# Weaving three mixer branches of a hybrid decoder layer into one instruction order

## The chip, the cores and the metric

The kernel runs on the 8 cores of one Trainium2 chip, with the same program on each core and other data. The metric is the device time in microseconds of the slowest core. No core waits for another: core c takes prompt sequence c and 16 of the 128 decode sequences.

## What is computed

One decoder layer on 2048 prompt tokens and 16 × 8 decode tokens per core, model width 1024:

- RMSNorm, then one input projection to 2560 columns, split into u (256), q, f, i, g (512 each) and qx (256).
- **Pooling branch**: trailing means of u over windows of 2, 4, 8 and 16 tokens, minus the token, then a small map per group.
- **HGRN branch**: a gated linear recurrence with 4 heads of 128 × 128 state. Per chunk of 128 tokens: `o = mask(q k^T) v + q S`, then `S = decay * (S + k^T v)`, with the cumulated gates folded into q and k; a norm per head and a silu gate follow.
- **Attention branch**: 4 heads of width 64 on 256 memory tokens, softmax without a maximum.
- The three results are concatenated (256 + 512 + 256), projected out and added to the residual; then RMSNorm, a gated ConvFFN (width 2816, causal convolution of width 3), a residual add and a last norm.

The decode tokens do the same with their own recurrent states, pooling and convolution histories, and cached memory keys and values.

## The kernel before, in words

**Order of the work.** `do_tile` (line 351) does one tile of tokens through the whole layer. It is called four times with 512 prompt tokens (tiles 0 to 3, lines 795 to 798), then once with the 128 decode tokens (the sample tile, line 857). All five run one after another.

**How the order is set.** Nothing plans it: each call of `S.op` (line 75) appends one instruction to the queue of its engine, and each engine works its queue strictly in that order. `deps` (line 53) puts a semaphore wait ahead of an instruction for each buffer that it reads or writes and that another instruction still holds. So the order of the Python calls is the order on each engine. A wait at the head of a queue holds all that is queued behind it on that engine.

**PSUM.** `PS()` (line 156) hands out the 8 banks in rotation. Who writes a bank waits for the last reader of that bank.

**Stages of one tile.** Input projection (lines 363 to 394), pooling (403 to 457), HGRN (460 to 579), attention (583 to 647), output projection (650 to 657), norm (659), up-projection with convolution (669 to 708), down-projection (732 to 742), last norm (744 to 753). Pooling, HGRN and attention are called here the mix stage. Within it, in program order:

- Pooling, for two channel halves c: a ladder of shifted adds (lines 421, 422, 434, 436) and mean-minus-token steps (`comb`, line 427) on VectorE, one matmul and one ScalarE eviction (line 447).
- HGRN, elementwise part, per head h: `stA` (1 - f and the log gate on ScalarE, lines 468 and 470), `stB` (cumulative scan on VectorE, line 476), `stC` (two exponentials on ScalarE, lines 482 and 483), `stD` (scaled q, scaled k and the end decay on VectorE, lines 489 to 494). The buffers K1, A and E2 exist twice, so `stA(h+2)` waits for `stD(h)`. Line 496 writes out the order of these calls by hand.
- HGRN, chunk part: for each of the 4 chunks of 128 tokens four transposes of the scaled k (line 503) and an eviction (505); then per chunk the scores (512), the mask (514), the output matmuls (521), their eviction (523), the state product (526), the state add and decay (527, 528) and a bf16 copy of the state (529), on which the next chunk's output matmuls wait.
- HGRN, norm part, per head: square (573), a matmul with ones (575), Ln and Exp (576, 577), two VectorE products into the mixer result `mixT` (578, 579).
- Attention, for each pair of heads `pr`: four score matmuls of 64 rows (592) with an Exp each (593) into `PTa`, eight matmuls of 128 rows × 64 columns for values and sums (600, 604), a VectorE reciprocal (607) and a product (608).

**The sample tile** differs in the mix stage: `kstep` steps a generator (`pre2`, line 835) that transposes 8 groups of cached keys as their loads land, each group's transposes also releasing the next load; the recurrent state exists 16 times, so the output takes 4 × (1 + 16) small matmuls (lines 535, 538) and the state update 16 rounds of one matmul and three VectorE instructions (`stV`, `stU`, lines 547 to 559); attention has 128 score matmuls of 64 rows × 8 columns (622) and 256 matmuls of 128 × 64 with 8 columns (636, 641).

**Weights** come through a ring of 4 slots (`wneed`, line 229), loaded three blocks ahead on the GpSimd DMA queue; in tile 0 they come as f32 from the inputs and are written back as bf16 by the SyncE queue for the later tiles. The tokens of the next tile are loaded over `GS` and `osb` (line 668) on the SyncE queue, once the HGRN norm part has read them.

Of the kernel before, what the change touches and what calls it, by code (L numbers as in the profile page):

```python
# [8 lines left out]
ALU = mybir.AluOpType  # L9
# [123 lines left out]
def build():  # L133
# [14 lines left out]
    with ExitStack() as es:  # L148
# [7 lines left out]
        def PS():  # L156
            i = S.psn % 8
            S.psn += 1
# [98 lines left out]
        try:  # L257
# [93 lines left out]
            def do_tile(B, t0, first, sample, X):  # L351
# [51 lines left out]
                pA, pB, dsb = B['pA'], B['pB'], B['d']  # L403
                for c in range(2):
                    kstep(1)
                    if sample:
                        Xv = X['xp'][:, c, :, :]
                        L = 23
                        sl = lambda buf, n: buf[:, 0:16 * n].rearrange("p (b n) -> p b n", b=16)
                        xs = lambda a, b_: Xv[:, :, a:b_]  # L410
                        xkey = 'xp'
                    else:
                        u = B['u']
                        if first and c == 0:
                            S.op('dve', lambda e: e.memset(u[:, :, 0:15], 0.0), writes=['u'])
                        L = 15 + T
                        sl = lambda buf, n: buf[:, 0:n]
                        xs = lambda a, b_, c=c: u[:, c, a:b_]
                        xkey = 'u'
                    sv = lambda buf, n, a, b_: (sl(buf, n)[:, :, a:b_] if sample else sl(buf, n)[:, a:b_])  # L420
                    S.op('dve', lambda e: e.tensor_tensor(out=sl(pA, L - 1), in0=xs(1, L), in1=xs(0, L - 1), op=ALU.add), reads=[xkey], writes=['pA'])
                    S.op('dve', lambda e: e.tensor_tensor(out=sl(pB, L - 3), in0=sv(pA, L - 1, 2, L - 1), in1=sv(pA, L - 1, 0, L - 3), op=ALU.add), reads=['pA'], writes=['pB'])
                    uview = xs(15, L)
                    dv = dsb[:, c, :].rearrange("p (b t) -> p b t", t=8) if sample else dsb[:, c, :]

                    def comb(plo, phi, buf, n, off, wsel, dv=dv, uview=uview):
                        S.op('dve', lambda e: e.scalar_tensor_tensor(out=dv[plo:phi], in0=sv(buf, n, off, off + (8 if sample else T))[plo:phi], scalar=invw[plo:phi, c:c + 1],
                                                                      in1=uview[plo:phi], op0=ALU.mult, op1=ALU.subtract),
                             reads=[wsel, xkey, 'cst'], writes=['d'])
                    if c == 0:  # L430
                        comb(0, 64, pA, L - 1, 14, 'pA')
                        comb(64, 128, pB, L - 3, 12, 'pB')
                    else:
                        S.op('dve', lambda e: e.tensor_tensor(out=sl(pA, L - 7), in0=sv(pB, L - 3, 4, L - 3), in1=sv(pB, L - 3, 0, L - 7), op=ALU.add), reads=['pB'], writes=['pA'])
                        comb(0, 64, pA, L - 7, 8, 'pA')
# [479 lines left out]
```

How the kernel before makes its waits and increments, by code:

```python
    def _wait(s, eng, key, val):  # L45
        if key == eng and (eng in ('pe', 'sp') or not SAME_ENGINE_SYNC):
            return
        if s.seen[eng].get(key, 0) >= val:
            return
        s.seen[eng][key] = val
        s.E[eng].wait_ge(s._semh(key), val)
# [23 lines left out]
    def op(s, eng, fn, reads=(), writes=(), inc=True):  # L75
        psr = [b for b in reads if isinstance(b, tuple) and b[0] == 'ps']
        if psr:
            reads = [b for b in reads if b not in psr]
            writes = list(writes) + psr
        s.deps(eng, reads, writes)
        ins = fn(s.E[eng])
        if inc:
            s.cnt[eng] += 1
            ins.then_inc(s.sem[eng], 1)
            tok = (eng, s.cnt[eng])
        else:
            tok = (eng, s.cnt[eng] + 1)
        s._record(tok, reads, writes)
        return ins
# [1 line left out]
    def dma(s, eng, chan, out, in_, reads=(), writes=(), **kw):  # L91
        s.deps(eng, reads, writes)
        if chan not in s.dsem:
            s.dsem[chan] = [s.es.enter_context(s.nc.semaphore('d_' + chan)), 0]
        ins = s.E[eng].dma_start(out=out, in_=in_, **kw)
        s.dsem[chan][1] += 16
        ins.then_inc(s.dsem[chan][0], 16)
        s._record((chan, s.dsem[chan][1]), reads, writes)
```

## Time and profile before

| | us |
|---|---|
| time, median of 2 runs (1388.86 to 1391.58) | 1390.22 |
| the profiled execution, its own time | 1390.43 |
| its span on the slowest core (core 6) | 1389.4 |
| spans of the other cores | 1365.3 to 1388.1 |
| input projection ends to output projection starts, tile 2 | 659.96 to 725.39 |
| the same in the sample tile | 1197.44 to 1302.14 |

The span runs from the first to the last instruction of the slowest core; the time has about 1 us around it. Times in the rows below are us from the start of the span. PE is TensorE's matmuls, PEld its weight loads, DVE VectorE, ACT ScalarE, POOL GpSimd, SP SyncE. The granted clock of TensorE is 0.5 at 1.2 GHz and 1.0 at 2.4 GHz.

### The profile page before, as it was taken

The numbers are of one execution on the slowest core, as the hardware profiler recorded it, in microseconds if no ns is written. First come the engines' busy times: TensorE is split into PE (matmuls) and PEld (weight loads), VectorE is DVE, ScalarE is ACT, GpSimd is POOL, SyncE is SP. The second block draws the span as 40 slices with busy tenths as digits, with TensorE's granted clock in tenths as the row PEclk, the third lists the DMA queues.
The fourth block names the chain that finished last, engine by engine and source line by source line (L and its number), as shares of the span: only waits on it lengthen the run. The fifth ranks groups of instructions, "written<-read, shape, count | busy, mean of one in ns | idle before, by whom it ended". The sixth has DMA issues, their size and how long they took to land.

```text
span 1389.4 us, 17408 instructions; the slowest of 8 cores (1365.3 to 1389.4 us)
## 1 busy us (share of the span) xinstructions
PE 905.7 (65%) x5823; PEld 529.9 (38%) x5823; DVE 587.4 (42%) x1100; ACT 516.1 (37%) x863; POOL 91.4 (7%) x141
## 2 busy tenths in 40 slices
PE   2292479777934699699237996963679793333565
PEld 1152134236622244385213435732234382321454
DVE  1135435432253455423543553344445522128154
ACT  2335344340344344513533444335254402241142
POOL 1010011110000000000000000000000000210010
PEclk9595579889975799899557998985689996655577
DMA  7996368999831234327011452450024426991474
GB/s 127 244 171 105 122 121 141 186 196 206 294 130 35 86 100 154 125 92 273 31 61 61 152 182 76 141 223 8 31 91 152 167 75 193 243 141 55 146 264 148
DMA packets 94887, 192.82 MB, mean 139 GB/s; under 512 B 12023, under 2 KB 72070, under 8 KB 80688
## 3 DMA queue, kind: packets, MB, share of 16 engines
q0 software_dynamic: 72064, 130.59, 39.8%
q1 hardware_dynamic: 22736, 61.12, 12.7%
q8 instruction: 48, 0.79, 0.2%
q14 instruction: 39, 0.32, 0.1%
HBM read 184.53 MB, written 39.18 MB: 161 GB/s over the span
## 4 chain that ended last, share of the span: by engine, by line
PE 47%; DVE 15%; DMA 14%; ACT 14%; issue 8%; DVEq 1%; ACTq 0%; POOL 0%; SPq 0%; POOLq 0%
PE ps L252 42%; DMA sb_ring<-w_up 4%; DMA sb_ring<-w_dn 3%; DMA sb_kst<-ck 2%; DVE sb_mT L703 2%; DVE sb_hT L320 2%; ACT sb_QSall L684 2%; DVE sb_QSall L686 2%; ACT sb_PTa L593 1%; DMA sb_xres<-x_tok 1%; ACT sb_THall L683 1%; DVE sb_A_sb L476 1%; ACT sb_K L468 1%; ACT sb_THall L470 1%; DVE sb_R_sb L607 1%
## 5 line engine op out<-in xcount | busy, mean ns | idle before, releaser
L252 PE MATMUL ps<-sb_hT,sb_ring 128*128 128x512 bf16 (+2 forms) x2416 | 480.8, 362 | 59.2 <-DMA sb_ring<-w_up 19.2
L252 PEld LDWEIGHTS ps<-sb_hT,sb_ring 128*128 128x128 bf16 x2416 | 227.3, 103 | 307.6 <-issue 100.6
L252 PE MATMUL ps<-sb_ring,sb_mT 128*128 128x256 bf16 x1496 | 172.3, 279 | 33.6 <-ACT sb_hb L307 26.1
L252 PEld LDWEIGHTS ps<-sb_ring,sb_mT 128*128 128x128 bf16 x1496 | 149.4, 100 | 56.5 <-issue 35.7
L683 ACT ACTIVATE sb_THall<-ps 128x512 f32<-128x512 f32 x88 | 52.6, 598 | 212.4 <-DVE sb_THall L682 143.5
L95 POOL DMA_DIRECT2D sb_ring<-wscr x88 | 46.6, 530 | 945.4 <-PE ps L252 877.6
L686 DVE SCALAR_TENSOR_TENSOR sb_QSall<-sb_THall,sb_prm,sb_QSall 128x512 f32<-128x512 f32 x88 | 66.1, 751 | 56.3 <-ACT sb_QSall L684 56.3
L738 DVE TENSOR_TENSOR sb_xres<-ps,sb_xres 128x256 f32<-128x256 f32 x68 | 28.8, 424 | 139.7 <-PE ps L252 139.3
L252 PE MATMUL ps<-sb_ring,sb_mixT 128*128 128x512 bf16 x272 | 72.3, 435 | 21.2 <-DVE sb_mixT L608 18.2
L307 ACT ACTIVATE sb_hb<-sb_xres 128x1024 bf16<-128x1024 f32 x24 | 25.4, 1056 | 140.5 <-DVE sb_xres L656 104.5
L318 PE MATMUL ps<-sb_idb,sb_hb 128*128 128x128 bf16 x288 | 30.7, 275 | 63.9 <-ACT sb_hb L313 58.6
L684 ACT ACTIVATE sb_QSall<-ps,sb_prm 128x512 f32<-128x512 f32 x88 | 68.4, 777 | 8.8 <-ACT sb_THall L683 0.7
L688 DVE SCALAR_TENSOR_TENSOR sb_QSall<-sb_THall,sb_prm,sb_QSall 128x512 f32<-128x512 f32 x88 | 66.1, 751 | 9.5 <-DVE sb_QSall L686 0.5
L320 DVE TENSOR_TENSOR sb_hT<-ps,sb_prm 128x1024 bf16<-128x1024 bf16 x36 | 44.1, 1224 | 60.4 <-PE ps L318 55.8
L703 DVE TENSOR_TENSOR sb_mT<-ps,sb_QSall 128x512 bf16<-128x512 f32 (+1 forms) x110 | 66.4, 604 | 4.2 <-ACT sb_QSall L702 3.0
L702 ACT ACTIVATE sb_QSall<-sb_QSall 128x512 f32<-128x512 f32 (+1 forms) x110 | 61.1, 555 | 6.0 <-DVE sb_QSall L688 5.1
L685 DVE COPY sb_carry<-sb_THall 128x2 f32<-128x2 f32 x88 | 14.9, 169 | 112.5 <-ACT sb_THall L683 112.5
L745 ACT ACTIVATE sb_hb<-sb_xres 128x1024 bf16<-128x1024 f32 x17 | 18.0, 1057 | 111.4 <-DVE sb_xres L738 111.4
L503 PE MATMUL ps<-sb_idb,sb_kAT 128*128 128x128 bf16 x68 | 8.0, 308 | 77.6 <-DVE sb_eAe L494 74.4
L252 PEld LDWEIGHTS ps<-sb_ring,sb_mixT 128*128 128x128 bf16 x272 | 29.4, 109 | 64.5 <-issue 41.0
L394 DVE CAST sb_vtk<-ps 128x256 bf16<-128x256 f32 x34 | 14.4, 424 | 88.1 <-PE ps L252 87.9
L318 PEld LDWEIGHTS ps<-sb_idb,sb_hb 128*128 128x128 bf16 x288 | 24.0, 123 | 71.5 <-issue 71.4
(172 smaller groups left out, 962.8 us busy)
## 6 DMA issues: line engine op xcount, KB each, us to landing
sb_ring<-wscr POOLq DMA_DIRECT2D x72, 1024.0 KB, 5.5
sb_ring<-wscr POOLq DMA_DIRECT2D x16, 1408.0 KB, 6.6
wscr<-sb_ring SPq DMA_DIRECT2D x18, 1024.0 KB, 7.1
sb_ring<-w_up POOLq DMA_DIRECT2D x22, 512.0 KB, 8.1
sb_xres<-x_tok SPq DMA_DIRECT2D x17, 512.0 KB, 11.9
y_tok<-sb_xres SPq DMA_DIRECT2D x17, 512.0 KB, 4.9
sb_ring<-w_dn POOLq DMA_DIRECT2D x4, 1408.0 KB, 38.6
wscr<-sb_ring SPq DMA_DIRECT2D x4, 1408.0 KB, 11.6
```

The lines of the kernel that those rows point to most:

```text
L95: ins = s.E[eng].dma_start(out=out, in_=in_, **kw)
L252: S.op('pe', lambda e, l=l, r=r, i=i: e.matmul(out_ap, lhsT=l, rhs=r, start=(i == 0), stop=(i == n - 1)), reads=reads, writes=[pskey], inc ...
L307: S.op('act', lambda e, i_=i_, src=src: e.activation(out=hbs[i_ % 2][:], in_=src, func=AF.Square, accum_out=stat[:, i_:i_ + 1]), reads=rd, ...
L318: S.op('pe', lambda e, kk=kk, hb=hb, pb=pb: e.transpose(out=pb[:, kk * 128:(kk + 1) * 128], in_=hb[:, kk * 128:(kk + 1) * 128], identity=i ...
L320: S.op('dve', lambda e, col0=col0, pb=pb: e.tensor_tensor(out=dstT[:, :, col0:col0 + 128], in0=pb.rearrange("p (k n) -> p k n", k=8), in1= ...
L683: S.op('act', lambda e, asb=asb, pa=pa: e.activation(out=asb[:, 2:2 + T], in_=pa[:, 0:T], func=AF.Copy), reads=[ka], writes=[ak_])
L684: S.op('act', lambda e, pa=pa, j=j, cbuf=cbuf: e.activation(out=cbuf, in_=pa[:, 0:T], func=AF.Identity, scale=cw(2, j), bias=cb(j)), reads ...
L686: S.op('dve', lambda e, asb=asb, j=j, cbuf=cbuf: e.scalar_tensor_tensor(out=cbuf, in0=asb[:, 1:1 + T], scalar=cw(1, j), in1=cbuf, op0=ALU. ...
L688: S.op('dve', lambda e, asb=asb, j=j, cbuf=cbuf: e.scalar_tensor_tensor(out=cbuf, in0=asb[:, 0:T], scalar=cw(0, j), in1=cbuf, op0=ALU.mult ...
L702: S.op('act', lambda e: e.activation(out=gbuf, in_=cbuf, func=AF.Gelu_apprx_tanh), reads=[ck_], writes=[gk_])
L703: S.op('dve', lambda e: e.tensor_tensor(out=mT[:, j, 0:T], in0=pb_[:, 0:T], in1=gbuf, op=ALU.mult), reads=[kb, gk_], writes=['mT%d' % j] + ...
L738: S.op('dve', lambda e, p=p, sub=sub, q=q: e.tensor_tensor(out=xres[:, sub, q * 256:(q + 1) * 256], in0=p[:, 0:256], in1=xres[:, sub, q * ...
```

## The change

Pooling, HGRN and attention become three generators that yield between instructions. A loop takes one step of each in turn (HGRN first, then pooling, then attention) until all have ended; the instructions themselves stay. One call of `next` is called a round below. `PS(n)` now skips banks whose readers have not been appended yet (n is the count of readers). Attention and pooling take their scratch from `hb0` and `hb1` where they shared `R` and `t1` with HGRN. In the sample tile attention idles for 24 rounds and then finishes the key transposes.

```diff
+        s.ps_open = {}
...
+            for b in psr:
+                s.ps_open[b[1]] -= 1
+                if s.ps_open[b[1]] <= 0:
+                    del s.ps_open[b[1]]
...
-        def PS():
-            i = S.psn % 8
-            S.psn += 1
+        def PS(n=1):
+            for _ in range(8):
+                i = S.psn % 8
+                S.psn += 1
+                if i not in S.ps_open:
+                    break
+            else:
+                raise RuntimeError('no free PSUM bank')
+            S.ps_open[i] = n
             return psb[i], ('ps', i)
...
+                def g_pool():
...
+                        yield
+                        S.op('dve', lambda e: e.tensor_tensor(out=sl(pA, L - 1), in0=xs(1, L), in1=xs(0, L - 1), op=ALU.add), reads=[xkey], writes=['pA'])
+                        yield
+                        S.op('dve', lambda e: e.tensor_tensor(out=sl(pB, L - 3), in0=sv(pA, L - 1, 2, L - 1), in1=sv(pA, L - 1, 0, L - 3), op=ALU.add), reads=['pA'], writes=['pB'])
...
+                def g_hgrn():
...
-                stA(0); stB(0); kstep(); stA(1); stC(0); stB(1); kstep(); stD(0); stA(2); stC(1); stB(2); kstep(); stD(1); stA(3); stC(2); stB(3); kstep(); stD(2); stC(3); stD(3)
-                kstep(8)
+                    stA(0)
+                    yield
+                    stB(0)
+                    yield
+                    kstep()
+                    stA(1)
+                    yield
+                    stC(0)
+                    yield
...
+                    kstep(8)
+                    for cc in range(nsub):
+                        yield
+                        p, k = PS()
+                        pb = p[:].bitcast(BF16)
+                        for h in range(4):
+                            yield
+                            S.op('pe', lambda e, h=h, cc=cc, pb=pb: e.transpose(out=pb[:, h * 128:(h + 1) * 128], in_=kAT[:, h, cc * 128:(cc + 1) * 128], identity=idb[:]),
...
+                                for bq in range(16):
+                                    yield
+                                    S.op('pe', lambda e, h=h, bq=bq: e.matmul(pO[:, h * 128 + bq * 8:h * 128 + bq * 8 + 8], lhsT=S0b[:, bq, h, :], rhs=qAT[:, h, bq * 8:bq * 8 + 8],
...
+                def g_attn():
+                    qxT = B['qxT']
+                    Ra = G['hbs'][1][:].bitcast(F32); Rb = G['hbs'][0][:].bitcast(F32)
                     if sample:
+                        for _ in range(24):
+                            yield
+                        kstep(8)
...
+                                for mc in range(2):
+                                    yield
+                                    p, k = PS()
+                                    yield
+                                    mmg(p[:, 0:T], k, [(KT[rows, pr, mc * 128:(mc + 1) * 128], qxT[rows, pr, :])], ['KT', 'qxT'])
+                                    yield
+                                    S.op('act', lambda e, p=p, hh=hh, mc=mc: e.activation(out=PTa[:, hh, mc, :], in_=p[:, 0:T], func=AF.Exp, scale=0.125), reads=[k], writes=['PTa'])
+                            yield
+                            pO, kO = PS()
+                            yield
+                            pD, kD = PS()
...
+                            yield
+                            S.op('dve', lambda e, pD=pD: e.reciprocal(out=Ra[:, 0:T], in_=pD[:, 0:T]), reads=[kD], writes=['hb1'])
+                            yield
+                            S.op('dve', lambda e, pO=pO, pr=pr: e.tensor_tensor(out=mixT[:, 6 + pr, 0:T], in0=pO[:, 0:T], in1=Ra[:, 0:T], op=ALU.mult), reads=[kO, 'hb1'], writes=['mixT'])
...
+                gens = [g_hgrn(), g_pool(), g_attn()]
+                while gens:
+                    for g_ in list(gens):
+                        try:
+                            next(g_)
+                        except StopIteration:
+                            gens.remove(g_)
...
-                        pa, ka = PS()
+                        pa, ka = PS(2)
...
-                p, k = PS()
+                p, k = PS(2)
```

## Rows read from the trace of the kernel before

**Rows 1.** Page, section 4: the chain that ended last, by engine.

```profile
PE 47%; DVE 15%; DMA 14%; ACT 14%; issue 8%; DVEq 1%; ACTq 0%; POOL 0%; SPq 0%; POOLq 0%
```

**Rows 2.** Stretches of tile 2: length, PE PEld DVE ACT POOL busy, clock, DMA share, GB/s.

```profile
659.96:681.40 21.44, 0.38 (x1) 0.12 (x2) 12.56 (x20) 14.01 (x20) 0.53 (x1) 0.57 0.15 49
...
713.00:725.40 12.40, 3.97 (x21) 1.30 (x22) 8.20 (x5) 3.34 (x6) 0.00 (x0) 0.64 0.37 128
```

**Rows 3.** Chain that ended last, tile 2: start, length, what.

```profile
663.56 0.71 ACT sb_K L468
...
681.41 1.86 PE ps L503 x16
...
686.31 0.69 DVE sb_Sf L527
...
720.99 3.37 DVE sb_R_sb L607
...
725.39 16.81 PE ps L252 x64
```

**Rows 4.** Timeline of tile 2: start, length, engine, line, instruction, idle before.

```profile
653.27 0.70 DVE L421 TENSOR_TENSOR sb_pA<-sb_u_sb 128x526 f32<-128x526 f32 x1
...
659.83 0.60 ACT L387 ACTIVATE sb_qxT<-ps 128x512 bf16<-128x512 f32 x1 [1.13 <-PE ps L252]
...
662.36 0.18 DVE L457 COPY sb_u_sb<-sb_u_sb 128x30 f32<-128x30 f32 x1
...
666.55 1.23 DVE L476 TENSOR_TENSOR_SCAN sb_A_sb<-sb_cm,sb_THall 128x512 f32<-128x512 f32 x1 [4.01 <-ACT sb_THall L470]
...
712.35 0.75 DVE L579 SCALAR_TENSOR_TENSOR sb_mixT<-sb_t,sb_prm,sb_GS 128x512 bf16<-128x512 f32 x1
```

**Rows 5.** Groups by line, 659.96 to 725.39: count, busy, mean ns, idle before.

```profile
L607 DVE RECIPROCAL sb_R_sb<-ps 128x512 f32<-128x512 f32 x2 | 6.7, 3358 | 3.7 <-PE ps L604 3.7
L476 DVE TENSOR_TENSOR_SCAN sb_A_sb<-sb_cm,sb_THall 128x512 f32<-128x512 f32 x4 | 4.9, 1224 | 8.2 <-ACT sb_THall L470 8.2
L593 ACT ACTIVATE sb_PTa<-ps 128x512 bf16<-128x512 f32 x8 | 4.8, 595 | 3.6 <-PE ps L252 2.7
...
L489 DVE TENSOR_TENSOR sb_qAT<-sb_QSall,sb_A_sb 128x512 bf16<-128x512 f32 x4 | 2.8, 693 | 0.3 <-ACT sb_A_sb L483 0.3
```

**Rows 6.** Timeline of TensorE where the tile shape of matmuls changes.

```profile
709.29 0.58 PE L252 MATMUL ps<-sb_osq,sb_onesb 128*128 128x512 bf16 x1 [2.17 <-ACT sb_osq L573]
709.81 1.04 PE L252 MATMUL ps<-sb_qxT,sb_KT 64*128 64x512 bf16 x4
714.24 1.07 PE L600 MATMUL ps<-sb_PTa,sb_Vb 128*64 128x512 bf16 x4 [3.40 <-ACT sb_PTa L593]
...
1282.63 0.26 PE L252 MATMUL ps<-sb_osq,sb_onesb 128*128 128x128 bf16 x1 [1.21 <-ACT sb_osq L573]
1282.83 1.87 PE L622 MATMUL ps<-sb_qxT,sb_KTs 64*128 64x8 bf16 x128
```

**Rows 7.** Chain that ended last, sample tile.

```profile
1245.71 0.26 PE ps L535
...
1248.56 0.70 DVE sb_S0f L556
...
1279.56 0.29 DVE sb_t L578
...
1286.05 0.28 PE ps L636 x4
...
1293.21 3.71 issue
...
1302.14 6.50 PE ps L252 x16
```

**Rows 8.** Line 538: durations in ns, least, median, most.

```profile
L538 PE MATMUL ps<-sb_qAT,sb_S0b x64: 166/168/214, 1245.8 to 1247.8; 128*128 128x8 bf16 x64
```

**Rows 9.** Chain that ended last, tile 0.

```profile
229.10 10.33 DMA sb_ring<-w_up
```

More of the change, by code:

```diff
@@ L448, in do_tile @@
-                if not sample:
-                    u = B['u']
-                    if X.get('last'):
-                        for c in range(2):
-                            p, k = PS()
-                            S.op('pe', lambda e, p=p, c=c: e.transpose(out=p[0:15, c * 128:(c + 1) * 128], in_=u[:, c, T:T + 15], identity=ident), reads=['u', 'cst'], writes=[k])
-                            S.op('dve', lambda e, p=p, c=c: e.tensor_copy(out=X['ppo'][0:15, c * 128:(c + 1) * 128], in_=p[0:15, c * 128:(c + 1) * 128]), reads=[k], writes=['ppo'])
-                        S.dma('sp', 'o_pp', o_pool_p[:, :], X['ppo'][0:15, :], reads=['ppo'])
-                    else:
-                        S.op('dve', lambda e: e.tensor_copy(out=u[:, :, 0:15], in_=u[:, :, T:T + 15]), reads=['u'], writes=['u'])
@@ L496, in do_tile @@
-                stA(0); stB(0); kstep(); stA(1); stC(0); stB(1); kstep(); stD(0); stA(2); stC(1); stB(2); kstep(); stD(1); stA(3); stC(2); stB(3); kstep(); stD(2); stC(3); stD(3)
-                kstep(8)
-                chk('hgrn_ew')
-                for cc in range(nsub):
-                    p, k = PS()
-                    pb = p[:].bitcast(BF16)
-                    for h in range(4):
-                        S.op('pe', lambda e, h=h, cc=cc, pb=pb: e.transpose(out=pb[:, h * 128:(h + 1) * 128], in_=kAT[:, h, cc * 128:(cc + 1) * 128], identity=idb[:]),
-                             reads=['kAT', 'idb'], writes=[k], inc=(h == 3))
-                    S.op('act', lambda e, cc=cc, pb=pb: e.activation(out=B['kAk'][:, cc, :], in_=pb[:, 0:512], func=AF.Copy), reads=[k], writes=['kAk'])
@@ L568, in do_tile @@
-                if (not sample) and X.get('last'):
-                    S.dma('sp', 'o_hp', o_hgrn_p.rearrange("h d v -> d h v"), X['Sf'][:], reads=['Sf'])
-                chk('hgrn')
-                osq, R, t1 = B['osq'], B['R'], B['t1']
-                for h in range(4):
-                    S.op('act', lambda e, h=h: e.activation(out=osq[:], in_=osb[:, h, :], func=AF.Square), reads=['osb'], writes=['osq'])
-                    p, k = PS()
-                    mmg(p[:, 0:T], k, [(onesb[:], osq[:])], ['onesb', 'osq'])
-                    S.op('act', lambda e, p=p: e.activation(out=R[:], in_=p[:, 0:T], func=AF.Ln, scale=1.0 / 128, bias=epsc), reads=[k, 'small'], writes=['R'])
-                    S.op('act', lambda e: e.activation(out=R[:], in_=R[:], func=AF.Exp, scale=-0.5), reads=['R'], writes=['R'])
-                    S.op('dve', lambda e, h=h: e.tensor_tensor(out=t1[:], in0=osb[:, h, :], in1=R[:], op=ALU.mult), reads=['osb', 'R'], writes=['t1'])
-                    S.op('dve', lambda e, h=h: e.scalar_tensor_tensor(out=mixT[:, 2 + h, 0:T], in0=t1[:], scalar=onorm(h), in1=GS[:, h, :], op0=ALU.mult, op1=ALU.mult),
-                         reads=['t1', 'GS%d' % h, 'prm'], writes=['mixT'])
@@ L765, in build @@
             for sub in range(2):
-                p, k = PS()
+                p, k = PS(2)
                 mmg(p[:, :], k, [(memT[:, kk, sub * 128:(sub + 1) * 128], w8(wkv)[:, kk, :]) for kk in range(8)], ['hT', wk])
```

493 lines of the change are left out of this document (296 added, 197 removed).

## The prediction, made blind

> **What bounds the kernel now.** I read the page's chain first: TensorE has 47% of it, VectorE, ScalarE and DMA some 14 to 15% each [rows 1], so no engine alone sets the end; each stage has its own limit. Then the stretches of tile 2, for the mix stage, which is what the change touches. It lasts from 659.96 to 725.39, 65.4 us; in its first 21.4 us TensorE is busy for 0.38 us, and in its last 12.4 us for 3.97 us, at a granted clock of 0.5 to 0.64 [rows 2]. So it is a chain of dependences, not a full engine. The chain itself names the links [rows 3]: ScalarE's gates start at 663.56, the transposes of the scaled k at 681.41, the first state add at 686.31, and attention's second reciprocal, 3.37 us, at 720.99; the output projection starts at 725.39. The timeline gives the rest [rows 4]: ScalarE ends the input projection's evictions at 660.43, pooling's VectorE work runs from 653.27 to 662.54, its first part under the last matmuls of the input projection, and HGRN's last product ends at 713.10. Attention thus holds the end alone for 725.39 - 713.10 = 12.3 us, and pooling delays the gates by 663.56 - 660.43 = 3.1 us. Four prompt tiles have this pattern; I work out tile 2. In the sample tile the chain goes through the small output matmuls (1245.71), a state update bound by VectorE (1248.56 to 1279.56), then attention (1286.05 to 1302.14) [rows 7].
>
> **What moves in a prompt tile.** No instruction is added or removed; the rounds decide. HGRN takes 149 steps, pooling 18, attention 49. So all of attention is appended ahead of HGRN's first state add (round 59), and none of it lies beside the long chunk and norm parts behind it. Those, from the first state add to the last product, take 713.10 - 686.31 = 26.8 us [rows 3, 4], and stay as they are. What counts is how much later that first state add comes. Step by step, in the new order:
>
> 1. Elementwise part (rounds 1 to 16). ScalarE's gates start at 660.4 rather than 663.56. But the first scan (round 2) is now ahead of pooling on VectorE, so pooling loses its cover under the input projection: the scan waits for the first log gate, which put it at 666.55, 3.0 behind the gates [rows 3, 4], and now at 663.4. From there VectorE has four scans of 1.22, four times scaled q, scaled k and decay (two instructions of 0.69 and a short one, overlapping: about 1.4) and ten pooling instructions of 0.7, most with a gap of 0.1 [rows 4, 5]: 4.9 + 5.6 + 7.5 = 18.0, to 681.4. About 0.9 is lost where the first scaled q waits for exponentials. The last scaled k is done at 682.3; before it was at 681.3. Cost: +1.0.
>
> 2. First head pair. TensorE's order is now value matmul, transpose, value matmul, transpose. This costs twice. In the trace the eight value matmuls run as two overlapping streams, four in 1.07 us at a clock of 0.5 [rows 6], where 512 columns at 1.2 GHz are 0.43 each; interleaved with full-width transposes they run singly. And a change of tile shape has a price: the 64-row matmul starts 0.52 behind the start of a full one of 512 columns, and 0.20 behind one of 128 columns (0.107 at 1.2 GHz) [rows 6], so about 0.1 past the columns. Nine such turns, five value matmuls at 0.53 and four transposes at 0.21 with the three matmuls ahead of them: 4.25 us until the sums are ready, at 686.55.
>
> 3. Reciprocal and product, 3.36 + 0.69 + waits of 0.15 = 4.2 [rows 5], to 690.75. Banks hold what is next: counting the rotation, the third score matmul of the second pair gets the bank of the first pair's output, so it waits for that product, and HGRN's transposes are queued behind it on TensorE.
>
> 4. Score matmul 0.6, Exp 0.6, eviction of a transpose 0.6 (the same size), Exp 0.6, waits: 2.7, to 693.45. Then the second eight value matmuls, with the four score matmuls of HGRN's first chunk between them, as in step 2: 3.85, to 697.3.
>
> 5. The mask (one instruction of 0.7, as the products of [rows 5], and its wait), the second reciprocal and its product, which stand ahead of the state add on VectorE: 5.2, to 702.5.
>
> So the first state add moves from 686.31 to 702.5, and the end from 725.39 to 702.5 + 26.8 + 0.2 = 729.5: **+4.1 us**. Attention's 12.3 us go and 16.2 come. Without any price for the turns, and with the value matmuls still in two streams, steps 2 and 4 shrink by 2.3 and 1.65, and the tile comes to about +0.2. I take 4.1, as the rows show both the turns and the streams. Downwards I allow -3 (a wait that I placed too late), upwards +6.
>
> Tile 0 has eight small corrections and a memset more, which shift pooling by five rounds: four of its 0.7 instructions leave step 1 and five of under half that length enter, so about -1.7: +2.4. Behind it, loads of w_up hold the chain from 229.10 on [rows 9]; they are released by ring slots and shift with the tile. The next tile's tokens are now loaded during the output projection, 12 us later, with two write-backs queued behind them on SyncE, ahead of that stretch; I put that at 0 and keep +4 in the range, the order of half a load of 10.33. In the other tiles the same loads have 100 us.
>
> Prompt tiles: 3 × 4.1 + 2.4 = **+14.7**.
>
> **The sample tile.** The key groups land as before, their transposes stay in order, so the elementwise part ends with them, and the queue of GpSimd's loads keeps its order. Behind that, TensorE's queue alternates one small HGRN output matmul (full tile, 8 columns) with one attention score matmul (64 rows, 8 columns), 68 pairs, before the first state update matmul (round 102). Before, the same 68 took 1245.71 to 1248.01, 2.3 us (the update's VectorE part starts at 1248.56 [rows 7]), as they share a shape; the 128 score matmuls took 1.87 us [rows 6]. Now each one turns the shape: by step 2's 0.1 past the columns, 0.11 each, 0.22 a pair, 15.0 in all: +12.7. From below, without a price, the 68 score matmuls add 1 us; from above, if each waits for the whole duration of the one ahead, 0.166 [rows 8], a pair is 0.33 and the sum +20. I take the middle, which is the row nearest to it. The state update then goes as before (three VectorE instructions a round hide two score matmuls), and at its end 1.1 of the 1.87 us of score matmuls no longer stand on the chain, while the value matmuls still come last. They hold an idle stretch of 3.71 us of no shown cause [rows 7]; it may shrink, which I leave to the range. Sample tile: **+11.6**.
>
> The Trainium skill speaks against this change too: TensorEngine Tiling (Array Packing), section Tiling Modes, says that changing the tiling mode, other than the tile, drains the engine. The trace agrees for the turn from full to 64 rows (0.52 and 0.20 us); no row shows the turn back. By the rule both turns cost, as I took it; by the rows alone the turn back could be free, and the sum would be about half, +13, or 1403.
>
> **Edits at no cost.** Skipping banks is done when the program is built; 6 to 7 banks left in rotation suffice for pairs of writer and reader. The scratch in `hb0` and `hb1` was last used by the norm ahead of the input projection, 60 us earlier. `PS(2)` in the up-projection changes nothing, as the rotation there did not wrap within a pair.
>
> **Sum.** 14.7 + 11.6 = +26.3 on the profiled execution's 1390.43: 1416.7, so 1417. It stands 0.2 over the median of 1390.22, which I neglect.
>
> **Rivals.**
> - *A: turns are free.* The array overlaps tiles of different shape, as it does two of one shape. For it: the streams of [rows 6]. Against it: 0.52 and 0.20 there. Then 3 × 0.2 - 1.5 in the prompt tiles and +1 - 1.1 in the sample tile: about -1, 1389. The change moves attention without gaining, since what it removes at the end of a tile comes back ahead of the state add. Not slower.
> - *B: attention hides.* If the reciprocals run while TensorE transposes and nothing queues behind them, the first state add stays within 3 us of 686.31, and each prompt tile gains 12.3 - 3 = 9: 4 × 9 = 37 and a few us in the sample tile, 1350. For it: VectorE is busy for 12.6 of the first 21.4 us [rows 2]. Against it: two reciprocals and products of 4.2 each stand ahead of the state add in VectorE's strict order.
> - *C: turns cost whole durations.* The sample tile by its upper bound (+20 - 1.1) and the prompt tiles at +6: 19 + 24 = 43, 1433.
>
> **Chances.** Forecast 0.58, A 0.22, B 0.08, C 0.12. About 2%, 27.8 us, is what a measurement of this kernel can tell from no change, so slower begins at 1418. The forecast spreads about ±8 and lies 1 us below that line: slightly under half of it, 0.26, goes to slower, with C 0.38; faster has B's 0.08; the rest, 0.54, is within. The range runs from A's 1389 less 3 to C's 1433: 1386 to 1433; the likeliest case's own range is 1409 to 1425.
>
> **What would show it.** Right: in tile 2 of the changed kernel the first state add comes some 42 us behind the gates' start rather than 23; score matmul three of the second pair waits for a VectorE product; the stretch of line-538 matmuls lasts some 15 us; mix stages last some 69.5 us. Wrong: 68 pairs done within 4 us, value matmuls still in two streams among transposes, or a state add that starts before the second reciprocal.

## The result

The changed kernel takes 1416.39 us, median of 11 runs, beside 1391.65 for the kernel before (10 runs): the ratio is 1.016, with a 95% interval from 1.0124 to 1.0197. The medians are of all runs, while the ratio leaves out executions that ran some per cent slower than the rest of the same kernel, so it is not the quotient of the two. It means 22 us more (17 to 27), within 2%. The forecast was 1417. The profiled execution of the changed kernel took 1430.83 (span 1429.8), 14 us over its median; the surplus lies in the loads of w_up in tile 0, treated below, so the comparison goes stage by stage.

I call mix stage what lies between the end of the last eviction of the input projection (`qxT`, line 398) and the first matmul of the output projection, and take the median of the eight cores in the profiled execution. All times in us:

| kernel | tile 0 | tile 1 | tile 2 | tile 3 | sample | sum | whole, median | ratio (95%) |
|---|---|---|---|---|---|---|---|---|
| before | 66.9 | 66.1 | 65.0 | 65.1 | 102.9 | 366.0 | 1391.65 | 1 |
| changed | 69.8 | 69.9 | 69.0 | 71.0 | 112.7 | 392.4 | 1416.39 | 1.016 (1.0124 to 1.0197) |

The five stages grow by 2.9, 3.8, 4.0, 5.9 and 9.8: 26.4, where the prediction had 26.3. The stretches behind them, from the first matmul of the output projection to the first of the down-projection, give back 0.8 and 2.3 in tiles 2 and 3 (122.3 to 121.5, 122.2 to 119.9). How far such figures repeat can be read from the experiments below: where the edit leaves a stage as it is, the prompt tiles come out within 0.5 us of this row, and the sample tile between 112.0 and 113.3.

**Tile 2.** It stands 25.91 later in the new trace (the eviction of line 398 at 685.74, of line 387 at 659.83 [rows 4]). First the page's chain by engine, then the stretches ahead of and behind the first state add (columns as in [rows 2]):

```profile
PE 47%; DMA 16%; DVE 16%; ACT 11%; issue 8%; DVEq 0%; ACTq 0%; POOL 0%; SPq 0%; POOLq 0%
```

```profile
686.34:728.26 41.92, 17.21 (x62) 5.49 (x62) 25.41 (x32) 20.31 (x32) 0.37 (x1) 0.59 0.07 25
728.26:755.30 27.04, 7.50 (x48) 4.90 (x49) 13.08 (x20) 11.65 (x19) 0.00 (x0) 0.53 0.06 20
```

The shares of the chain hardly move [rows 1], and in neither stretch is an engine full: the stage is still a chain of dependences. The second stretch is the old one, 27.04 beside 26.8 from state add to last product. What was added is all in the first: 41.92, where it was 686.31 - 660.43 = 25.9 [rows 3, 4], so 16.0 came there for the 12.3 of attention alone that went at the end. TensorE's timeline shows why:

```profile
708.57 0.63 PE L711 MATMUL ps<-sb_PTa,sb_onesb 128*64 128x512 bf16 x1
709.14 0.29 PE L572 MATMUL ps<-sb_idb,sb_kAT 128*128 128x128 bf16 x1
709.35 0.64 PE L711 MATMUL ps<-sb_PTa,sb_onesb 128*64 128x512 bf16 x1
709.92 0.29 PE L572 MATMUL ps<-sb_idb,sb_kAT 128*128 128x128 bf16 x1
...
714.44 0.50 PE L572 MATMUL ps<-sb_idb,sb_kAT 128*128 128x128 bf16 x3
717.25 0.58 PE L263 MATMUL ps<-sb_qxT,sb_KT 64*128 64x512 bf16 x1 [2.31 <-DVE sb_mixT L717]
```

Behind the first three value matmuls, a matmul of 512 columns and a transpose now alternate one by one: start to start 0.57 and 0.21, where the columns at 1.2 GHz are 0.43 and 0.11. In [rows 6] four value matmuls, running as two streams, took 1.07. The last line is the bank: the third score matmul of the second pair starts when the first pair's product has read the bank that it is given, after 2.31 us in which the transposes queued behind it stand too. On VectorE:

```profile
712.88 3.36 DVE L715 RECIPROCAL sb_hb<-ps 128x512 f32<-128x512 f32 x1 [4.34 <-PE ps L711]
716.41 0.69 DVE L717 TENSOR_TENSOR sb_mixT<-ps,sb_hb 128x512 bf16<-128x512 f32 x1 [0.17 <-DVE sb_hb L715]
723.60 0.69 DVE L587 TENSOR_TENSOR sb_PT<-ps,sb_cst 128x512 bf16<-128x512 f32 x1 [6.49 <-PE ps L263]
724.21 3.35 DVE L715 RECIPROCAL sb_hb<-ps 128x512 f32<-128x512 f32 x1
727.66 0.69 DVE L717 TENSOR_TENSOR sb_mixT<-ps,sb_hb 128x512 bf16<-128x512 f32 x1
728.26 0.68 DVE L606 TENSOR_TENSOR sb_Sf<-sb_Sf,ps 128x512 f32<-128x512 f32 x1
```

The second reciprocal and product stand between the mask and the first state add, although the four matmuls that give the add its sums, from 724.88 on, were through by 725.3.

**Sample tile.** TensorE's timeline where the 68 pairs begin, the weight loads (PEld) included, then the chain that ended last (start, length, what), to set beside [rows 7]:

```profile
1277.56 0.10 PEld L733 LDWEIGHTS ps<-sb_qxT,sb_KTs 64*128 64x128 bf16 x1
1277.56 0.18 PE L733 MATMUL ps<-sb_qxT,sb_KTs 64*128 64x8 bf16 x1
1277.67 0.10 PEld L621 LDWEIGHTS ps<-sb_qAT,sb_S0b 128*128 128x128 bf16 x1
1277.68 0.19 PE L621 MATMUL ps<-sb_qAT,sb_S0b 128*128 128x8 bf16 x1
1277.80 0.10 PEld L733 LDWEIGHTS ps<-sb_qxT,sb_KTs 64*128 64x128 bf16 x1
```

```profile
1277.36 0.27 PE ps L617
...
1294.16 0.70 DVE sb_S0f L640
...
1323.76 0.70 DVE sb_S0f L640
1324.61 0.55 issue
...
1330.42 0.24 PE ps L751 x2
...
1335.40 2.60 issue
...
1340.42 0.97 DVE sb_hb L761
...
1343.28 5.79 PE ps L263 x16
```

The same chain in the kernel before, where [rows 7] leaves out what is needed here:

```profile
1279.01 0.55 issue
...
1287.68 1.95 issue
...
1299.27 0.97 DVE sb_R_sb L644
```

Each matmul starts 0.12 behind the other shape's, so a pair takes 0.24; from the first of them to the first state update it is 16.80 (2.85 before). The update keeps its length up to its last state add, 1294.16 to 1324.46 beside 1248.56 to 1278.86. Behind that the tail is 18.67 (1324.61 to 1343.28), where it was 1302.14 - 1279.01 = 23.1. It shrinks in two places: up to the first value matmul it takes 5.81 where it took 7.04 (to 1330.42 and to 1286.05), and from there to the first reciprocal 10.00 where it took 13.22 (to 1340.42 and to 1299.27). Idle stretches with no releaser shown are 2.60 of the latter now and 1.95 + 3.71 before, so they make up 3.1 of its 3.2.

**Tile 0's loads.** One row of the chain, to set beside [rows 9]:

```profile
234.98 14.31 DMA sb_ring<-w_up
```

From the first matmul of tile 0's output projection to the first of its down-projection the cores took 124.7 to 136.7 us before and 131.2 to 154.5 in this execution, the slowest core 154.5. In the first two experiments below, whose tile 0 is unchanged, it took 125.2 to 138.1 and 124.3 to 133.9. In the profiled executions of experiments 8 and 9 the slowest core again took 154. So this stretch spreads between executions; by the medians of the cores in the first two experiments (132.3 and 130.6, before 129.9) the change adds at most some 2 us to it.

### The profile page after: what moved, and what is told of

The parts are those of the page before. It is cut to its first block, busy times and chain, and to the rows that moved or that the text cites. A ratio compares the mean times of both kernels' runs of the same rounds, so it can differ in the third digit from the quotient of the medians.

```text
span 1429.8 us, 17380 instructions; the slowest of 8 cores (1399.7 to 1429.8 us)
## 1 busy us (share of the span) xinstructions
PE 953.3 (67%) x5823; PEld 545.9 (38%) x5823; DVE 583.8 (41%) x1100; ACT 512.8 (36%) x863; POOL 91.4 (6%) x141
## 4 chain that ended last, share of the span: by engine, by line
PE 47%; DMA 16%; DVE 16%; ACT 11%; issue 8%; DVEq 0%; ACTq 0%; POOL 0%; SPq 0%; POOLq 0%
PE ps L263 41%; DMA sb_ring<-w_up 6%; DMA sb_ring<-w_dn 3%; DMA sb_kst<-ck 2%; DVE sb_hb L715 2%; DVE sb_mT L833 2%; DVE sb_hT L331 2%; ACT sb_QSall L814 2%; DVE sb_QSall L816 2%; DMA sb_xres<-x_tok 1%; ACT sb_THall L813 1%; DVE sb_A_sb L508 1%; PE ps L706 1%; PE ps L711 1%; DMA sb_ring<-w_kv 1%
## 5 line engine op out<-in xcount | busy, mean ns | idle before, releaser
L263 PE MATMUL ps<-sb_ring,sb_mT 128*128 128x256 bf16 x1496 | 173.5, 281 | 34.5 <-ACT sb_hb L318 22.6
L816 DVE SCALAR_TENSOR_TENSOR sb_QSall<-sb_THall,sb_prm,sb_QSall 128x512 f32<-128x512 f32 x88 | 66.1, 751 | 53.5 <-ACT sb_QSall L814 53.4
L263 PE MATMUL ps<-sb_ring,sb_mixT 128*128 128x512 bf16 x272 | 69.0, 420 | 16.9 <-DVE sb_mixT L673 13.9
L814 ACT ACTIVATE sb_QSall<-ps,sb_prm 128x512 f32<-128x512 f32 x88 | 68.4, 777 | 8.2
L818 DVE SCALAR_TENSOR_TENSOR sb_QSall<-sb_THall,sb_prm,sb_QSall 128x512 f32<-128x512 f32 x88 | 66.1, 751 | 9.9 <-DVE sb_QSall L816 0.9
L263 PE MATMUL ps<-sb_d_sb,sb_wbd 128*128 128x512 bf16 (+1 forms) x10 | 5.3, 526 | 70.1 <-DVE sb_d_sb L443 56.6
```

The costliest lines, as they stand in the source:

```text
L263: S.op('pe', lambda e, l=l, r=r, i=i: e.matmul(out_ap, lhsT=l, rhs=r, start=(i == 0), stop=(i == n - 1)), reads=reads, writes=[pskey], inc ...
L814: S.op('act', lambda e, pa=pa, j=j, cbuf=cbuf: e.activation(out=cbuf, in_=pa[:, 0:T], func=AF.Identity, scale=cw(2, j), bias=cb(j)), reads ...
L816: S.op('dve', lambda e, asb=asb, j=j, cbuf=cbuf: e.scalar_tensor_tensor(out=cbuf, in0=asb[:, 1:1 + T], scalar=cw(1, j), in1=cbuf, op0=ALU. ...
L818: S.op('dve', lambda e, asb=asb, j=j, cbuf=cbuf: e.scalar_tensor_tensor(out=cbuf, in0=asb[:, 0:T], scalar=cw(0, j), in1=cbuf, op0=ALU.mult ...
```

## The experiments

Each kernel is the changed one with one edit, unless said otherwise. The figures of stages stand together behind the last.

**1. The sample tile in its old order.**

```
+                if sample:
+                    gens = []
+                    for g_ in (g_pool(), g_hgrn(), g_attn()):
+                        for _ in g_:
+                            pass
```

> The sample tile runs its three parts one behind the other again (pooling, HGRN, attention); the prompt tiles stay interleaved. My account (turns of tile shape between the 68 small HGRN matmuls and 68 score matmuls cost 14 us there, and 4.5 us come back at the tile's end): the sample tile's mix stage goes from 113.3 us to about 104, the stretch from the first small HGRN matmul to the first state update from 16.8 to 2.9 us, and the whole from 1416 to about 1407; the prompt tiles keep their 69 to 71 us. Rival (the sample tile is later because its loads of keys and states come later): the mix stage stays above 109 us, and the whole within 4 us of 1416.

Chain of the sample tile:

```profile
1263.72 0.27 PE ps L617
...
1266.57 0.70 DVE sb_S0f L640
```

The stretch is 2.85 again (1263.72 to 1266.57), the tail, here from the end of the update's last instruction, 22.6 (17.8 in the changed kernel; medians), the mix stage 104.0, and the whole 1405.22 (ratio 1.0079, 1.0052 to 1.0106). My account holds, and the stage lies below the rival's 109. The loads of keys play no part in it: the last key eviction comes 43.5 us behind the input projection here, 43.2 in the changed kernel and 42.7 before.

**2. The sample tile's score matmuls in two blocks of 64.**

```
-                                        yield
+                                        if bi == 0 and mc == 0 and h == 0:
+                                            yield
                                         S.op('pe', lambda e, bq=bq, ...
...
+                            for _ in range(63):
+                                yield
                             for par in range(2):
```

> Only in the sample tile, attention's score matmuls are issued in two blocks of 64, each in one round, in place of one a round; every other instruction keeps its round. My account (what costs is the turn between two tile shapes, 0.12 us each way): the 68 small HGRN matmuls take some 2.3 us again and a block about 1 us, so the stretch from the first of them to the first state update falls from 16.8 to about 4 to 5 us, and the whole from 1416 to about 1404; attention's end stays as short as in the changed kernel. Rival (the price is that of a score matmul at this place, 0.12 us whatever stands beside it): 68 of them still take 8 us, the stretch stays above 10 us, and the whole falls to 1410 at most.

Timeline around the second block, on the slowest core:

```profile
1265.46 0.26 PE L617 MATMUL ps<-sb_PT,sb_vtk 128*128 128x128 bf16 x1 [0.94 <-DVE sb_PT L587]
...
1267.58 0.48 PE L734 MATMUL ps<-sb_qxT,sb_KTs 64*128 64x8 bf16 x24
...
1269.13 0.69 PE L734 MATMUL ps<-sb_qxT,sb_KTs 64*128 64x8 bf16 x40 [1.06 <-issue]
...
1270.58 0.69 DVE L640 TENSOR_TENSOR sb_S0f<-sb_S0f,ps 128x512 f32<-128x512 f32 x1 [4.06 <-PE ps L263]
```

The same score matmuls that took 0.12 each now take 0.02 (0.48 for 24), and the stretch falls to 5.3 (median of the cores; 5.1 in these rows), of which 1.06 is a stop with no releaser shown. The first block runs ahead of the stretch, in 1.01. The mix stage is 102.7, the whole 1408.31 (1.01, 1.0077 to 1.0123), 4 us over the figure I gave. The rival's 10 us is excluded: the neighbour sets the price, not the instruction.

**3. The prompt tiles' value matmuls in blocks of eight.**

```
                                 for mc in range(2):
-                                    yield
+                                    if hh == 0 and mc == 0:
+                                        yield
...
                                 for mc in range(2):
-                                    yield
...
-                            yield
+                            for _ in range(8):
+                                yield
                             S.op('dve', lambda e, pD=pD: e.reciprocal(
```

> Only in the prompt tiles, the eight value and sum matmuls of a head pair are issued in one round, in place of one a round; every other instruction keeps its round. My account (the turns, and the loss of two overlapping streams, cost 2.3 us in the first pair and 1.65 us in the second, both ahead of the first state add): the mix stage of tile 2 falls from 69 to about 65 us, likewise in the other prompt tiles, the block itself takes about 2.2 us, and the whole falls from 1416 to about 1401. Rival (the granted clock of 0.5 sets the time of these matmuls, not their neighbours): a block takes 8 x 0.43 = 3.4 us and more, a tile gains 1 us at most, and the whole stays at 1411 or more.

TensorE in tile 2:

```profile
692.95 1.08 PE L707 MATMUL ps<-sb_PTa,sb_Vb 128*64 128x512 bf16 x4
693.81 1.07 PE L711 MATMUL ps<-sb_PTa,sb_onesb 128*64 128x512 bf16 x4
694.82 0.93 PE L572 MATMUL ps<-sb_idb,sb_kAT 128*128 128x128 bf16 x7
...
699.43 0.58 PE L263 MATMUL ps<-sb_qxT,sb_KT 64*128 64x512 bf16 x1 [2.51 <-DVE sb_mixT L718]
```

The two streams are back: eight matmuls in 1.87 (692.95 to 694.82). The rival's 3.4 a block is excluded. The mix stage of tile 2 falls by 4.5, to 64.5 (step 2 and step 4 together: 3.95), and the bank's wait stays, as it should. The edit gives back the streams and the turns at once and does not say what each is worth. The whole is 1407.51 (1.0089, 1.0056 to 1.0122): 9 us less, not 15. The stages alone give 2.1 + 5.1 + 4.5 + 4.4 = 16. The intervals of the two ratios leave 3 to 17 us for the difference, so the totals do not contradict the stages; where the rest went, if it went, stays open.

**4. Banks in the order in which they came free.**

```
-            for _ in range(8):
-                i = S.psn % 8
-                S.psn += 1
-                if i not in S.ps_open:
-                    break
-            else:
-                raise RuntimeError('no free PSUM bank')
+            i = S.ps_free.pop(0)
...
                     del s.ps_open[b[1]]
+                    s.ps_free.append(b[1])
```

> A PSUM bank is taken from the free ones in the order in which they were freed, in place of the rotation; no instruction changes its place. My account (the third score matmul of the second head pair gets the bank that the first pair's product still reads, and TensorE stands 2.31 us for it, with HGRN's transposes behind): that wait goes, the second reciprocal of a prompt tile starts 2.3 us earlier and the first state add too, each prompt tile's mix stage falls by about 2.3 us, and the whole from 1416 to about 1407. Rival (the second pair waits for the first reciprocal on VectorE in any case): the wait moves to another instruction, the second reciprocal starts where it did, within 0.5 us, and the whole stays within 2 us of 1416.

The third score matmul and the second reciprocal of tile 2:

```profile
698.10 0.50 PE L568 MATMUL ps<-sb_idb,sb_kAT 128*128 128x128 bf16 x3
698.53 0.61 PE L259 MATMUL ps<-sb_qxT,sb_KT 64*128 64x512 bf16 x1
```

```profile
706.16 3.36 DVE L711 RECIPROCAL sb_hb<-ps 128x512 f32<-128x512 f32 x1 [0.30 <-PE ps L707]
```

The wait of 2.31 is gone. The second reciprocal starts 1.7 us earlier, not 2.3, as it now waits for TensorE's sums instead. Tiles 1 and 2 gain 2.3 and 1.7, tile 3 gains 3.3, tile 0 nothing. The whole is 1405.68 (1.0078, 1.005 to 1.0106). The rival, that the start would move by less than 0.5, is excluded.

**5. The second reciprocal behind the last state update.**

```
-                            yield
+                            for _ in range(74 if pr == 1 else 1):
+                                yield
                             S.op('dve', lambda e, pD=pD: e.reciprocal(
```

> Only in the prompt tiles, the second head pair's reciprocal and product are issued 73 rounds later, behind the last state update, where VectorE stood 3.6 us in the kernel before; everything else keeps its round. My account (this reciprocal and its product, 4.05 us, stand between the first mask and the first state add on VectorE): the first state add follows the mask as soon as TensorE has its sums, some 2.9 us earlier, most of the reciprocal hides in the later gap, a prompt tile's mix stage falls by 2 to 3 us, and the whole from 1416 to about 1406. Rival (the first state add waits for TensorE in any case): it starts within 0.5 us of where it did, the reciprocal is added later, and a tile stays the same or grows by up to 1 us.

```profile
720.46 3.35 DVE L716 RECIPROCAL sb_hb<-ps 128x512 f32<-128x512 f32 x1
723.92 0.69 DVE L718 TENSOR_TENSOR sb_mixT<-ps,sb_hb 128x512 bf16<-128x512 f32 x1
```

```profile
724.87 0.59 PE L263 MATMUL ps<-sb_osq,sb_onesb 128*128 128x512 bf16 x1 [5.91 <-DVE sb_mixT L718]
```

A miss in the total: 1418.21 (1.019, 1.0138 to 1.0243), no gain, and tile 2 at 68.4. The first half of my account held: the first state add came 39.08 behind the last eviction, 41.93 in the changed kernel, 2.85 earlier. The second half did not: the norm's first matmul stood 5.91 us for the late product. It is the bank again. A bank counts as free as soon as the instruction that reads it has been appended to its queue, so the next request in the rotation can get a bank that is about to be read. Experiment 8 tests that.

**6. Pooling ahead of the rounds, prompt tiles.**

```
+                if not sample:
+                    for _ in gens.pop(1):
+                        pass
                 while gens:
```

> Only in the prompt tiles, all of pooling is issued ahead of the rounds, as in the kernel before; HGRN and attention stay interleaved. My account (pooling's VectorE work loses its cover under the input projection, which costs 1.0 us more than the 3.1 us that the gates gain): the last scaled k of tile 2 comes 0.5 to 1.2 us earlier, measured from the last eviction of the input projection, a prompt tile's mix stage falls by about 1 us, and the whole from 1416 to about 1412. Rival (the earlier gates are a gain, and pooling beside HGRN is hidden by ScalarE's work): the gates start 3.1 us later, the last scaled k too, and a tile grows by 2 us or more.

Tile 2, last eviction and last scaled k:

```profile
671.54 0.60 ACT L398 ACTIVATE sb_qxT<-ps 128x512 bf16<-128x512 f32 x1 [1.13 <-PE ps L263]
...
693.17 0.69 DVE L522 TENSOR_TENSOR sb_kAT<-sb_K,sb_E 128x512 bf16<-128x512 f32 x1
```

The last scaled k ends 21.7 behind the last eviction, 22.0 in the changed kernel: 0.3 earlier, less than the 0.5 to 1.2 that I gave. The rival's later k is excluded. The mix stages fall by 1.5, 2.6, 1.4 and 3.7, more than 0.3: in tile 2 the first reciprocal starts 0.95 earlier, and the wait for the bank, now at the fourth score matmul, is 1.48 where it was 2.31. TensorE's rows show where the 0.95 comes from, first in the changed kernel, then here:

```profile
707.20 0.58 PE L263 MATMUL ps<-sb_d_sb,sb_wbd 128*128 128x512 bf16 x1 [10.97 <-DVE sb_d_sb L443]
707.72 1.06 PE L706 MATMUL ps<-sb_PTa,sb_Vb 128*64 128x512 bf16 x2
```

```profile
691.30 1.03 PE L706 MATMUL ps<-sb_PTa,sb_Vb 128*64 128x512 bf16 x2 [15.97 <-ACT sb_PTa L696]
...
694.01 0.27 PE L572 MATMUL ps<-sb_idb,sb_kAT 128*128 128x128 bf16 x1 [1.25 <-DVE sb_eAe L526]
```

In the changed kernel pooling's last matmul stands in TensorE's queue until VectorE has done pooling's last step, and the first value matmuls stand behind it: they start 21.4 behind the last eviction, and the first transpose, queued behind three of them, 22.8. Here those three start at 19.2, and the first transpose waits for HGRN alone and starts at 21.9. So interleaved pooling cost 0.3 on VectorE and 0.6 in TensorE's queue, and shifted the rest against the banks.

The kernel before had its last scaled k at 20.8, 0.9 ahead of this run. ScalarE's rows here show an exponential of attention between HGRN's instructions:

```profile
684.40 0.57 ACT L696 ACTIVATE sb_PTa<-ps 128x512 bf16<-128x512 f32 x1
684.88 0.62 ACT L514 ACTIVATE sb_E<-sb_A_sb 128x512 f32<-128x512 f32 x1
```

From the third head's scan to the fourth's it is 4.93 here and 4.45 in the kernel before; no run takes the exponentials alone away. The whole, 1413.84 (1.0153, 1.0095 to 1.0211), can't be told from the changed kernel's.

**7. Every piece of attention at a round of its own.** A helper lets a generator yield until a given round. The calls in a prompt tile are below; those of the sample tile are left out, and `pv` now puts the value matmuls of both heads ahead of the sums:

```
+                        for r_, a_ in ((4, (0, 0, 0)), (6, (0, 0, 1)), (8, (0, 1, 0)), (10, (0, 1, 1))):
+                            yield from until(r_)
+                            qk(*a_)
+                        yield from until(11)
+                        v0 = pv(0)
...
+                        rec(v0[2], v0[3])
+                        yield from until(47)
+                        mul(0, v0[0], v0[1])
+                        yield from until(66)
+                        v1 = pv(1)
+                        yield from until(120)
+                        rec(v1[2], v1[3])
+                        yield from until(128)
+                        mul(1, v1[0], v1[1])
```

> Every part of attention is put at a round of its own. Prompt tiles: pooling ahead of the rounds but for its last eviction; score matmuls and exponentials in rounds 4 to 16, value matmuls in one block each (rounds 11 and 66), the reciprocals behind HGRN's last scaled k and behind the last state update, their products behind the first mask and the first gated product. Sample tile: the score matmuls in two blocks beside the first two state updates, the value matmuls in 16 blocks beside the last ones. My account (nothing is wrong with interleaving as such; what costs is where the pieces stand in the queues): a prompt tile's mix stage falls to 51 to 56 us, 65.4 before the change, the sample tile's to some 90 us, and the whole to about 1332, at most 1350. Rival (attention's work beside HGRN slows HGRN by as much as it saves, whatever its place): a prompt tile stays at 62 us or more and the whole at 1370 or more.

The whole is 1330.63 (0.9562, 0.9517 to 0.9606), and the prompt stages 53.6 to 54.3, the sample stage 89.1, as my account had it: attention beside HGRN does not slow HGRN by what it saves. All pieces move at once, so this run does not say what each place is worth. One bank still stands in TensorE's queue, in tile 2, behind the first reciprocal:

```profile
657.42 1.01 PE L572 MATMUL ps<-sb_idb,sb_kAT 128*128 128x128 bf16 x8 [4.27 <-DVE sb_eAe L526]
660.76 1.01 PE L572 MATMUL ps<-sb_idb,sb_kAT 128*128 128x128 bf16 x8 [2.33 <-DVE sb_hb L717]
```

**8. Edits 4 and 5 together.**

> The late second reciprocal and the bank order by time of freeing, together. What the late reciprocal alone showed: the first state add came 2.85 us earlier in tile 2, and the end only 0.5 us, as the norm's first matmul stood 5.91 us for the bank that the late product still read. My account (a rotation that counts a bank as free once its reader is issued hands out banks that are still being read): with the bank order both waits go, the third score matmul's and the norm's; the first state add comes 4 to 5 us earlier than in the changed kernel, a prompt tile's mix stage falls to 63 to 65 us from 69, and the whole to about 1398. Rival (the reciprocal costs its 4 us wherever it stands on VectorE): the mix stage stays at 67 us, what the bank order gave alone, and the whole at 1406.

The norm's first matmul in tile 2:

```profile
726.24 0.58 PE L259 MATMUL ps<-sb_osq,sb_onesb 128*128 128x512 bf16 x1 [3.04 <-ACT sb_osq L657]
```

It waits for ScalarE, 3.04, as the kernel before did, no longer for the product. The first state add comes at 37.30 (41.93), 4.6 earlier, tiles 1 to 3 take 64.6, 63.9 and 65.0, and the whole 1397.2 (1.0034, 1.001 to 1.0057). My account holds in these tiles (tile 0 takes 67.3): most of the late reciprocal's 4.05 hides, 3.4 in tile 2 beside experiment 4, once the bank does not undo it.

**9. Edits 4 and 7 together.**

> The placed kernel with the bank order by time of freeing. In tile 2 of the placed kernel the second half of HGRN's transposes stood 2.33 us for the bank that the first reciprocal still read. My account: this wait goes, the first state add comes 1 to 2 us earlier, a prompt tile's mix stage falls from 53.7 to about 52 us, and the whole from 1331 to about 1324. Rival (the first mask waits for that reciprocal on VectorE anyway, ahead of it in the queue): the first state add moves by less than 0.5 us and the whole stays within 3 us of 1331.

```profile
671.43 1.87 PE L568 MATMUL ps<-sb_idb,sb_kAT 128*128 128x128 bf16 x16 [4.27 <-DVE sb_eAe L522]
```

All 16 transposes run through. The first state add comes 25.41 behind the last eviction (27.25 in the placed kernel), the prompt stages are 51.8 to 52.3, and the whole is 1321.82 (0.9519, 0.9468 to 0.9571): some 68 us below the kernel before, and the fastest kernel here. The rival's 0.5 is excluded. The interval of its ratio overlaps the placed kernel's; that it is the faster of the two rests on the stages, each prompt tile shorter by 1.8 to 2.0.

| kernel | tile 0 | tile 1 | tile 2 | tile 3 | sample | sum |
|---|---|---|---|---|---|---|
| 1 sample apart | 69.8 | 69.4 | 69.3 | 71.0 | 104.0 | 383.5 |
| 2 scores in blocks | 69.7 | 69.9 | 69.0 | 71.0 | 102.7 | 382.3 |
| 3 values in blocks | 67.7 | 64.8 | 64.5 | 66.6 | 113.2 | 376.9 |
| 4 oldest bank | 69.7 | 67.6 | 67.3 | 67.7 | 112.9 | 385.2 |
| 5 late reciprocal | 70.2 | 69.2 | 68.4 | 70.5 | 112.0 | 390.2 |
| 6 pooling first | 68.3 | 67.3 | 67.6 | 67.3 | 113.3 | 383.7 |
| 7 placed | 54.3 | 53.8 | 53.6 | 54.0 | 89.1 | 304.7 |
| 8 edits 4 and 5 | 67.3 | 64.6 | 63.9 | 65.0 | 112.4 | 373.2 |
| 9 edits 4 and 7 | 52.3 | 51.8 | 51.8 | 52.1 | 88.3 | 296.5 |

## Why the prediction was right, step by step

1. *Elementwise part.* Predicted end of the last scaled k, moved by the tile's 25.91: 708.2; in the trace 708.37. The sum is right. Its reason only in part: by experiment 6 pooling's lost cover is worth 0.3, not 1.0. With pooling ahead, the last scaled k still comes 0.9 later than in the kernel before; the exponential of attention that stands between HGRN's instructions on ScalarE there I had left out.
2. *First head pair.* The first reciprocal was predicted at 712.46 and starts at 712.88. Experiment 3 shows the cause: eight value matmuls are 1.87 in a block, and 4.5 less in tile 2 follows from the two blocks alone. One part is luck: of its 4.25 the sum leaves 0.76 for the three matmuls ahead, without a reason. In the trace they take 1.42 (707.72 to 709.14) and start 0.65 before the last scaled k is done, held until then by pooling's last matmul, a wait that the prediction did not have (experiment 6).
3. *The bank.* Predicted and there: 2.31 in tile 2. Tile 3 waits 3.28, at the second score matmul of the pair; it exceeds the 4.1 predicted by 1.8, and experiment 4, which brings tiles 1 to 3 to 67.3 to 67.7, gives it 3.3 where tile 2 gets 1.7, so nearly all of that is the bank.
4. and 5. *State add behind the second reciprocal.* Predicted 728.41, in the trace 728.26; the output projection 755.4, in the trace 755.30. Experiments 5 and 8 show that the order on VectorE is the reason, and that most of the 4.05 hides at a later place.

Prompt tiles: +14.7 predicted, 2.9 + 3.8 + 4.0 + 5.9 = 16.6 measured.

*Sample tile.* +11.6 predicted, 9.8 measured, from two terms that were off against each other. The 68 pairs take 0.24 each, not 0.22, so this stretch grows by 13.95 where I had 12.7. The tail shrinks by 4.5 where I had 1.1. Up to the first value matmul it shrinks by 1.2, so that term was right; the other 3.2 lie among the value matmuls, nearly all of it idle stretches of no shown cause, 5.66 in all before and 2.60 now. The prediction had named the longest of them, 3.71 [rows 7], and left it to its range.

The sum in stages is right to 0.1 with errors of both signs; that closeness is luck, as the stretches behind the mix stages of tiles 2 and 3, shorter by 3.1, which I did not foresee and whose cause stays open, belong in it as well: 26.4 - 3.1 = 23, and the ratio gives 22.

*The rivals.* A, turns that cost nothing, is out by the 0.24 of a pair. Experiments 2 and 3 take the alternations away, each in its own tiles, and get 10.0 and 16.1 us of those stages back, 26.1 of 26.4 (the totals fall by 8 and 9). Added up, though never run as one kernel, the change without the alternations would be worth nothing either way, which is A's world. B's gain exists, but not in this order: two reciprocals ahead of the state add, as the prediction had against it; with the pieces placed, experiment 7 has it. C, whole durations at each turn, is out: 0.33 a pair was its price. Its +6 in a prompt tile was nearly met by tile 3, 5.9, but by the bank.

The Trainium skill, TensorEngine Tiling (Array Packing), section Tiling Modes, says that a change of mode drains the engine. The trace agrees that a turn costs, now for both directions, with 0.12 from either shape to the other, where no row had shown the way back. Whether a drain or the weight load makes up the 0.12, no run separates. The Trainium skill, Perfetto Trace Analysis, section Optimization Strategy, says that interleaving stretches with different limits may help. The runs agree only once the pieces are placed (0.9519 of the kernel before); taken in turn, one instruction each, the same parts cost 1.6%.

## What to carry to other kernels

An interleaving is decided by its grain and its places: keep matmuls of one tile shape together, and put a long instruction of an in-order engine where that engine has a measured gap of its length, not where its turn in a rotation comes. A rotation that counts a buffer as free once its reader has been queued can hand out one that is about to be read; taking the one that has been free longest brought 1.7 to 3.3 us in tiles 1 to 3 and nothing in tile 0. Read one stage on all cores beside the total: unchanged prompt stages repeated within 0.5 us, where the totals here have intervals of 0.2 to 0.6% to either side, 3 to 8 us.

## What the runs showed of the hardware that I had not expected

With 8 columns the turn costs the same in both directions, and the rows show where: in the alternation each weight load of 0.10 starts with its own matmul (1277.56 and 1277.56, 1277.67 and 1277.68), one after the other, and 8 columns take 0.12. In a block, 24 matmuls of the same form took 0.48 with their loads.

Two streams on TensorE did not keep the program's order. For a head pair the program issues two value matmuls and two sums for the first head, then the same for the second, in the other 64 columns. In a block the trace has all four value matmuls (L707, from 692.95) ahead of the four sums (L711, from 693.81): the second head's start beside the first head's, not behind its sums. So a queue worked strictly in order is not what TensorE shows here; with a transpose behind the first three, as in the changed kernel, they start one by one, 0.43 apart.

A block of 64 small matmuls stood for 1.06 us in its middle with no releaser shown; long runs of such matmuls had idle stretches of 1.95, 3.71 [rows 7] and 2.60 in the sample tile too. What stops them was not tried. With these matmuls beside the state update (experiment 7) the tail behind the update fell to 7.9, from 17.8 in the changed kernel, while the update grew by 0.7 to 31.8 (medians of the cores), so the stops are hidden there or gone.
